# Eight short-row loads issued by ScalarE, two broadcast rows loaded later, one more matmul on zeros, in the opening of a decoder layer

## The chip, the cores and the metric

The kernel runs on one core of a Trainium2 chip. The metric is the device time of one execution in microseconds (us). The median of three timed runs of the kernel before is 606.46 us (606.16 to 607.21).

## The reference, cut to what matters

One decoder layer on x of 256 tokens by 1024 features, float32. Only the opening concerns the change:

```python
h = layer_norm(x, ln_in_g, ln_in_b)
proj = h @ w_in[0] + b_in[0]            # 1024 x 7620, columns go to
# conv (1024) | rnn q, f, i, g (4 x 512) | attention q (1024), latent c (128)
# indexer q (256), k (64), w (4) | three gates (3 x 1024)
y_conv, y_rnn, y_att = conformer_conv(...), hgrn2(...), dsa_attention(...)
h = layer_norm(ALPHA * h + (g0 * y_conv + g1 * y_rnn + g2 * y_att) @ w_out, ln_mix_g, ln_mix_b)
h = layer_norm(ALPHA * h + moe(h), ln_ffn_g, ln_ffn_b)   # 32 experts, top 4, and a shared one
```

The input norm's gain and bias are used twice: for the transposed h that feeds the projection, and for the token-major h that the residual of the first sublayer needs.

## The kernel before, in words

The kernel is written engine by engine; each engine runs its own list in the written order and waits on semaphores. Tokens are two blocks of 128. Weights stream through a ring of six slots of 2 MB. SyncE (SP) issues these loads in the order of the list `stream`: item 0 is the indexer's q columns (1 MB), items 1 and 2 hold the conv input and its gate (2 MB each), items 3 and 4 the attention queries, and so on. From item 6 on SP waits for the PE turn that frees the slot.

The order on each engine in the opening:

- SP (L406 to L441): block 0 of x, the input norm's gain and bias as short rows, two strips of token-major weights for slot 0 (L410, L411), then eight loads of short rows into `prow` (L413, L414, five at L416, L417), then stream item 0 (L418) and the rest (L441).
- ScalarE (ACT, L575 on): block 1 of x, the identity (L576), then the statistics and normalisation of block 1 (L578 to L584), the load of the other constants (L585), and half of the evacuations of the transposed h (L590).
- GpSimd (POOL, L491 on): five loads of small parameters, the powers of -0.5 that serve as reciprocal square roots (L489, L500), then, once stream item 0 is there, the kv gain (L502) and the two rows `gb_in` (the input norm's gain and bias copied to all 128 partitions, 0.5 MB each, L504). After the power for the latent's norm come `ri_bias` (L506), the store of the biases by distance (L509), their skewed reload (L511) and the level masks (L513).
- VectorE (DVE): statistics and normalisation of block 0 (L829 to L836), its half of the transposed h (L843), the token-major outputs of turn 0 (L852 to L868), `conv_in(0)` (L888), then the wait for `gb_in` and the token-major gain and bias on h (L919, L920), with `conv_in(1)` between the two blocks, the top keys of block 0, `conv_in(2)` and `conv_in(3)`, the top keys of block 1, and 19 convolution taps.
- TensorE (PE): nine matmuls on zeros whose result nobody reads (`keep_warm`, L1317, two records each), a transpose of the norm's rows (L1324), two more `keep_warm`, the 8 transposes of h's block 0 (L1298), the transposes of `prow` (L1330) and of the conv taps (L1332) and a small matmul (L1333), the 8 transposes of block 1, and then the projection in turns: turn 0 token-major (L1345), turn 1 the indexer's q (L1304), turn 2 two transposes (L1355), turn 3 the first conv columns, which needs stream items 1 and 2. Turns alternate between PSUM banks 0 and 1, and a turn waits for the evacuation of the one before last.

`prow` is waited for ahead of L1330: `pe.wait_ge(s_par, 16 * 8)`. Block 1 of h is ready when L584 has ended.

Of the kernel before, what the change touches and what calls it, by code (L numbers as in the profile page):

```python
# [32 lines left out]
P = 128  # L33
# [24 lines left out]
COL_AQ, COL_IDX, COL_GATE = 3072, 4096, 4548  # L58
# [14 lines left out]
def build(nc, x, ln_in_g, ln_in_b, w_in, b_in, conv_dw, conv_b, conv_ln_g, conv_ln_b, w_conv_proj,  # L73
# [7 lines left out]
    with ctx:  # L81
# [3 lines left out]
        def sem(name):  # L85
            return ctx.enter_context(nc.semaphore(name))
# [157 lines left out]
        def banks(a, n=1):  # L244
            return ps[:, a:a + n, :].rearrange("p b n -> p (b n)")
# [4 lines left out]
        s_w = [sem(f"weights_in_slot{i}") for i in range(WSLOTS)]; s_un = [sem(f"expert_weights_in_units{2 * i}and{2 * i + 1}") for i in range(NUNIT // 2)]  # L250
# [46 lines left out]
        def strip(w, c0, n=512):  # L297
            return w[:, c0:c0 + n].rearrange("(k p) n -> p k n", p=P)
# [32 lines left out]
        def slot(n, k, w):  # L331
            s = n % WSLOTS
            return ring[:, s * SLOT:s * SLOT + k * w].rearrange("p (k n) -> p k n", k=k)
# [10 lines left out]
        def unit(p, j):  # L344

            return UNITS[(6 * p + j) % NUNIT]
# [12 lines left out]
        def over(eng):  # L359
            eng.wait_ge(s_cnt, 1)  # L360
            return eng.value_load(count[0:1, 0:1], min_val=0, max_val=COUNT_MAX) > CAP
# [3 lines left out]
        prow = fz[:, 0:P]  # L365
# [16 lines left out]
        ssq, crs = small[:, 12:14], small[:, 14:16]  # L382
# [13 lines left out]
        def after_first(eng, s, value, i):  # L396

            if not (isinstance(i, int) and i == 0):
                eng.wait_ge(s, value)
# [4 lines left out]
        @block.sync  # L404
        def _(sp):
            sp.dma_start(h[:, 0, :], x[0, 0:P, :]).then_inc(s_x[0], 16)  # L406
            for i, a in enumerate((ln_in_g, ln_in_b)):
                sp.dma_start(ln_rows[8 * i:8 * i + 8, :], a.rearrange("(m p) -> m p", p=P)).then_inc(s_lnr, 16)
            w0 = slot(0, KD, N_IDX_COLS)
            sp.dma_start(w0[:, :, 0:P], strip(w_in2, COL_IDX, P)).then_inc(s_wc, 16)  # L410
            sp.dma_start(w0[:, :, C_KI:C_QI], strip(w_in2, COL_IDX + 3 * P, 64 + NH_I)).then_inc(s_wc, 16)  # L411

            sp.dma_start(prow[0:32, :], b_in[0, 0:4096].rearrange("(m p) -> m p", p=P)).then_inc(s_par, 16)  # L413
            sp.dma_start(prow[32:56, :], b_in[0, COL_GATE:COL_GATE + 3072].rearrange("(m p) -> m p", p=P)).then_inc(s_par, 16)  # L414
            for r, a in ((56, conv_b), (60, conv_ln_g), (64, conv_ln_b), (68, hgrn_gamma), (72, hgrn_norm_g)):
                sp.dma_start(prow[r:r + 4, :], a[0].rearrange("(m p) -> m p", p=P)).then_inc(s_par, 16)  # L416
            sp.dma_start(prow[76:78, :], b_in[0, COL_IDX + 128:COL_IDX + 384].rearrange("(m p) -> m p", p=P)).then_inc(s_par, 16)  # L417
            sp.dma_start(w0[:, :, C_QI:N_IDX_COLS], stream[0][0]).then_inc(s_w[0], 16)  # L418

            def load_unit(p, j):  # L420
                dst, sem_in = unit(p, j), s_un[(6 * p + j) % NUNIT // 2]
                if j < 4:
                    sp.dma_start(dst.rearrange("p (k n) -> p k n", k=KD // 2),
                                 gu_d[2 * p + j % 2, :, KD // 2 * (j // 2):KD // 2 * (j // 2 + 1), :]).then_inc(sem_in, 16)
                else:
                    sp.dma_start(dst.rearrange("p (f n) -> p f n", f=2), dn_d[2 * p + j - 4]).then_inc(sem_in, 16)

            for n, (src, k, w) in enumerate(stream):
                if n == 0:
                    continue  # L430
                if n == 16:
                    sp.wait_ge(s_on, 1)
                    load_unit(0, 0)
                    load_unit(0, 1)
                if n == 18:
                    sp.wait_ge(s_ot, 1)
                    load_unit(0, 2)
                    load_unit(0, 3)
                if n >= WSLOTS:
                    sp.wait_ge(s_turn, free_at[n - WSLOTS])  # L440
                sp.dma_start(slot(n, k, w), src).then_inc(s_w[n % WSLOTS], 16)  # L441
            for u in (*range(4, 12), 15, 12, 13, 14, *range(16, 6 * NPAIR)):
                p, j = divmod(u, 6)
                if u < NUNIT:
                    if u == 15:
                        sp.wait_ge(s_turn, free_at[15])
                    elif u == 14:
                        sp.wait_ge(s_sdn, 1)
                    elif u % 2 == 0:
                        sp.wait_ge(s_turn, free_at[16 + (u - 4) // 2])  # L450
                else:
                    p_out, j_out = divmod(u - NUNIT, 6)
                    if j_out in (0, 2):
                        sp.wait_ge(s_gh, 2 * p_out + j_out // 2 + 1)
                    elif j_out == 4:
                        sp.wait_ge(s_dn, 2 * (p_out + 1))
                load_unit(p, j)
            sp.wait_ge(s_gh, 2 * (NPAIR - 2))
            for dst, a in ((ffn_gain, ln_ffn_g), (ffn_bias, ln_ffn_b)):
                sp.dma_start(dst, a[0].rearrange("(a n) -> a n", a=1).to_broadcast((P, D))).then_inc(s_gb3, 16)  # L460
            with sp.If(over(sp)):
                sp.wait_ge(s_dn, 2 * NPAIR)

                def load(e):
                    after_first(sp, o_dn, e * 2, e)
                    sp.dma_start(ring[:, 0:SLOT].rearrange("p (k n) -> p k n", k=KD), gu_over[e]).then_inc(o_w, 16)
                    sp.dma_start(ring[:, SLOT:SLOT + 2 * D].rearrange("p (f n) -> p f n", f=2), dn_over[e]).then_inc(o_w, 16)

                load(0)
                with sp.Fori(1, NE) as e:  # L470
                    load(e)
            sp.wait_ge(s_y, 1)
            sp.dma_start(out[0, 0:P, :], h[:, 0, :]).then_inc(s_out, 16)
            sp.wait_ge(s_y, 3)
            sp.dma_start(out[0, P:SEQ, 512:D], h[:, 1, 512:D]).then_inc(s_out, 16)
            sp.wait_ge(s_out, 16 * 3)
# [3 lines left out]
        def _(pool_e):  # L480
            def rows(ap, n):
                return ap.rearrange("(a n) -> a n", a=1).to_broadcast((P, n))
# [3 lines left out]
            def power(t):  # L486
                powers[0] += 1
                pool_e.wait_ge(s_pin, powers[0])
                pool_e.tensor_tensor(t, t, minus_half.to_broadcast((P, t.shape[1])), ALU.pow).then_inc(s_pout, 1)  # L489
# [10 lines left out]
            pool_e.tensor_tensor(rstd[:, 1:2], rstd[:, 1:2], minus_half, ALU.pow).then_inc(s_pout, 1)  # L500
            pool_e.wait_ge(s_w[0], 16)
            pool_e.dma_start(kvg, rows(kv_norm_g[0], 128)).then_inc(s_kv, 16)  # L502
            for i, a in enumerate((ln_in_g, ln_in_b)):
                pool_e.dma_start(gb_in[:, i, :], rows(a, D)).then_inc(s_gb, 16)  # L504
            power(crs)
            pool_e.dma_start(ri_bias, rows(b_in[0, COL_RI:COL_RI + 512], 512)).then_inc(s_rib, 16)  # L506

            pool_e.wait_ge(s_bd, 1)
# [32 lines left out]
            for b in range(TB):  # L541
                power(rstd[:, b:b + 1])
            pool_e.wait_ge(s_fi, 1)
            _, first_places = nc.values_load_multi_w_load_instructions(first_i, engines=(mybir.EngineType.Pool,), min_val=0,
                                                                       max_val=SLOTS_ALL - CAP)
# [13 lines left out]
        def _(act):  # L559
            q = [0]  # L560

            def link(ins):
                q[0] += 1
                ins.then_inc(q_a, 1)
                act.wait_ge(q_a, q[0])
# [8 lines left out]

            act.dma_start(h[:, 1, :], x[0, P:SEQ, :]).then_inc(s_x[1], 16)  # L575
            act.dma_start(consts[:, 0, :], c_f32[:, 0, :]).then_inc(s_id, 16)  # L576
            act.wait_ge(s_x[1], 16)
            link(nc.scalar.activation(ln_scratch, h[:, 1, :], ACT.Copy, accum_out=mv[:, 1, 0:1]))  # L578
            link(nc.scalar.activation(mv[:, 2, 0:1], mv[:, 1, 0:1], ACT.Copy, scale=-1.0 / D))
# [705 lines left out]
        def _(pe):  # L1285
# [8 lines left out]
            def transpose_h(ready, done, b, value, bk):  # L1294

                pe.wait_ge(ready, value)
                for k in range(KD):
                    ins = T.transpose(banks(bk, 2)[:, k * P:(k + 1) * P], h[:, b, k * P:(k + 1) * P], ident)  # L1298
                ins.then_inc(done, 1)
# [16 lines left out]
            def keep_warm():  # L1316
                T.matmul(banks(0)[:, 0:SEQ], zeros[:, 0:P], zeros, start=True, stop=True)  # L1317
# [4 lines left out]
            pe.wait_ge(s_lnr, 32)  # L1322
            pe.wait_ge(s_id, 16)
            T.transpose(banks(1)[:, 0:16], ln_rows[0:16, :], consts[0:16, 0, 0:16]).then_inc(s_lnp, 1)  # L1324
            keep_warm()
            keep_warm()
            transpose_h(s_h0, s_hTp, 0, 1, 2)
            pe.wait_ge(s_par, 16 * 8)
            pe.wait_ge(s_rp, 16 * 3)
# [427 lines left out]
```

## Time and profile before

| what | us |
|---|---|
| median of the timed runs | 606.46 |
| profiled execution, its own time | 603.73 |
| its span, first to last instruction | 601.7 |
| PE busy | 585.4 (97%) |
| VectorE busy | 269.2 (45%) |
| ScalarE busy | 119.4 (20%) |
| GpSimd busy | 41.3 (7%) |

The page cuts the span into 40 slices of 15 us and gives the busy share of each in tenths, the clock granted to TensorE in tenths of full speed, the share of time in which the DMA engines were busy, and what they moved:

```
PE   7999999999999999999999999999999999999993
DVE  2227899869887821311113763343422222222216
PEclk8899999999999999999999999999999999999997
DMA  9997744233300049268074536999999999999921
```

PE is busy nearly always after the first slice. The granted clock is below full speed in the first two slices. A "releaser" in the views is what ended an engine's idle time.

### The profile page before, as it was taken

Reading aid. Unit: us, or ns where it says so; the run is one execution under the profiler, and the core shown is the slowest. Engines: PE = TensorE matmul, PEld = TensorE weight load, DVE = VectorE, ACT = ScalarE, POOL = GpSimd, SP = SyncE. Lnnn points to the kernel's source line nnn. Section 1 sums busy time; section 2 is a strip of 40 time slices with the busy share of each in tenths; the row PEclk is TensorE's granted clock in tenths of the full one; section 3 lists DMA queues with packets and bytes.
Section 4 is the critical chain, followed back from the end, with each engine's and each line's share of the span. In section 5 each row is a group of like instructions: output and inputs, shape, how many; then the busy total and the mean of one; then the engine's idle time right before and its main releaser. Section 6 shows DMA issues by size and latency. Waiting matters only on the chain.

```text
span 601.7 us, 7515 instructions
## 1 busy us (share of the span) xinstructions
PE 585.4 (97%) x3038; PEld 386.5 (64%) x3038; DVE 269.2 (45%) x585; ACT 119.4 (20%) x227; POOL 41.3 (7%) x69
## 2 busy tenths in 40 slices
PE   7999999999999999999999999999999999999993
PEld 5888888856888898888854974544443333333341
DVE  2227899869887821311113763343422222222216
ACT  4121111571412320000001300111111111111110
POOL 3110000000001001100001101101011000000000
PEclk8899999999999999999999999999999999999997
DMA  9997744233300049268074536999999999999921
GB/s 265 375 381 273 279 145 171 105 139 141 140 1 2 1 163 383 101 229 323 1 302 187 211 141 228 406 388 414 418 422 420 422 421 420 423 420 419 422 83 71
DMA packets 39426, 154.29 MB, mean 256 GB/s; under 512 B 3450, under 2 KB 5744, under 8 KB 27104
## 3 DMA queue, kind: packets, MB, share of 16 engines
q1 hardware_dynamic: 37360, 147.92, 63.1%
q0 software_dynamic: 1456, 4.63, 2.2%
q10 hardware_dynamic: 576, 1.25, 0.6%
q8 instruction: 25, 0.41, 0.3%
q14 instruction: 9, 0.07, 0.0%
HBM read 152.73 MB, written 1.06 MB: 256 GB/s over the span
## 4 chain that ended last, share of the span: by engine, by line
PE 85%; DVE 6%; DMA 4%; ACT 3%; SPq 1%; issue 1%; DVEq 0%; ACTq 0%
PE ps L1304 35%; PE ps L1629 18%; PE ps L1645 10%; PE ps L1312 5%; DMA ring<-in_w_in 4%; PE ps L1616 4%; PE ps L1597 3%; PE ps L1544 2%; PE ps L1457 1%; DVE pool L1228 1%; PE ps L1652 1%; PE ps L1679 1%; PE ps L1428 1%; PE ps L1605 1%; PE ps L1563 1%
## 5 line engine op out<-in xcount | busy, mean ns | idle before, releaser
L1304 PE MATMUL ps<-hT,ring 128*128 128x256 f32 x864 | 192.6, 381 | 2.0 <-DMA ring<-in_w_in 1.7
L1304 PEld LDWEIGHTS ps<-hT,ring 128*128 128x128 f32 x864 | 163.1, 190 | 24.8 <-issue 3.2
L1629 PE MATMUL ps<-ring,hT 128*64 128x512 f32 x384 | 84.8, 592 | 0.0
L1629 PEld LDWEIGHTS ps<-ring,hT 128*64 128x64 f32 x384 | 28.0, 137 | 54.4 <-issue 54.4
L1228 DVE SCALAR_TENSOR_TENSOR pool<-pool,ps 128x256 f32<-128x256 f32 x16 | 10.9, 681 | 98.4 <-ACT pool L759 98.4
L1242 DVE TENSOR_TENSOR y_low<-ps,y_high 128x512 fp32r<-128x512 f32 x32 | 22.1, 692 | 60.7 <-ACT y_high L766 60.7
L940 DVE SCALAR_TENSOR_TENSOR pool<-pool 128x256 f32<-128x256 f32 x120 | 47.8, 483 | 0.3
L1304 PE MATMUL ps<-pool,ring 128*128 128x256 f32 x192 | 45.4, 379 | 0.0
L1645 PE MATMUL ps<-ring,consts 128*64 128x512 f32 x192 | 43.9, 598 | 0.4 <-ACT consts L763 0.4
L1304 PEld LDWEIGHTS ps<-pool,ring 128*128 128x128 f32 x192 | 36.5, 190 | 4.9
L1048 DVE SCALAR_TENSOR_TENSOR pool<-pool,ps 128x256 f32<-128x256 f32 x16 | 6.7, 422 | 70.1 <-ACT pool L711 70.1
L552 POOL COPY hT<-pool 128x512 f32 x32 | 19.4, 639 | 203.1 <-PE ps L1629 96.5
L766 ACT CAST y_high<-ps 128x512 fp32r<-128x512 f32 x32 | 18.7, 585 | 67.3 <-PE ps L1645 67.3
L1645 PEld LDWEIGHTS ps<-ring,consts 128*64 128x64 f32 x192 | 12.9, 136 | 24.9 <-issue 24.9
L1629 PE MATMUL ps<-pool,hT 128*64 128x512 f32 x128 | 28.5, 593 | 0.0
L1616 PE MATMUL ps<-y_high,token_of 128*128 128x512 f32 x64 | 28.1, 439 | 0.3 <-DVE y_low L1242 0.3
L1312 PE MATMUL ps<-ring,pool 128*128 128x512 f32 x64 | 27.8, 592 | 0.0
L711 ACT ACTIVATE pool<-ps,params 128x256 f32<-128x256 f32 x24 | 11.3, 471 | 82.3 <-PE ps L1304 82.3
L759 ACT ACTIVATE pool<-ps 128x256 f32<-128x256 f32 x16 | 6.1, 384 | 106.6 <-PE ps L1629 106.6
L1616 PE MATMUL ps<-y_low,token_of 128*128 128x512 f32 x64 | 25.2, 394 | 0.0
L1312 PEld LDWEIGHTS ps<-ring,pool 128*128 128x128 f32 x64 | 12.1, 190 | 14.4 <-issue 14.3
L1629 PEld LDWEIGHTS ps<-pool,hT 128*64 128x64 f32 x128 | 9.1, 137 | 18.5 <-issue 17.7
(287 smaller groups left out, 607.5 us busy)
## 6 DMA issues: line engine op xcount, KB each, us to landing
ring<-in_w_expert_gu SPq DMA_DIRECT2D x48, 1024.0 KB, 11.5
ring<-in_w_in SPq DMA_DIRECT2D x14, 2048.0 KB, 13.4
ring<-in_w_expert_dn SPq DMA_DIRECT2D x24, 1024.0 KB, 10.6
pool<-in_w_expert_gu SPq DMA_DIRECT2D x16, 1024.0 KB, 8.9
pool<-in_w_expert_dn SPq DMA_DIRECT2D x8, 1024.0 KB, 11.4
ring<-in_w_out SPq DMA_DIRECT2D x2, 2048.0 KB, 13.8
ring<-in_w_att_proj SPq DMA_DIRECT2D x1, 2048.0 KB, 7.9
ring<-in_w_conv_proj SPq DMA_DIRECT2D x1, 2048.0 KB, 7.6
```

Of the source, the lines that this page charges most:

```text
L552: pool_e.tensor_copy(xw[p % 2][:, :, e * CAP:(e + 1) * CAP], xT[:, :, bass.ds(first_places[2 * p + e], CAP)]).then_inc(s_xw, 1)
L766: nc.scalar.copy(y_high[:, half * 512:(half + 1) * 512], banks(half)).then_inc(s_yh, 1)
L940: ins = V.scalar_tensor_tensor(conv[:, c, :], src, dw[:, c, k:k + 1], conv[:, c, :], ALU.mult, ALU.add)
L1228: V.scalar_tensor_tensor(hid.rearrange("s (f p) -> s p f", f=2), silu_e.rearrange("s (p f) -> s p f", f=2), slot_info[:, p % 2, 0:1], bank ...
L1242: V.tensor_tensor(y_low[:, half * 512:(half + 1) * 512], banks(half), y_high[:, half * 512:(half + 1) * 512].bitcast(F32), ALU.subtract).t ...
L1304: ins = T.matmul(dst, w[:, k, c0:c0 + m], src[:, k, :], start=(k == 0), stop=(k == nk - 1))
L1312: ins = T.matmul(dst, src[:, k, b * P:(b + 1) * P], w[:, k, c0:c0 + n], start=(k == 0), stop=(k == nk - 1))
L1544: ins = T.matmul(banks(6 + g)[:, f * SEQ + b * P:f * SEQ + (b + 1) * P], w[:, k, (2 * g + f) * P:(2 * g + f + 1) * P], hT[:, k, b * P:(b + ...
L1597: ins = T.matmul(banks(0, 2)[:, k * SEQ:(k + 1) * SEQ], part_[:, c], one_hot[:, b, :], start=(b == 0 and m == 0), stop=(b == 1 and m == 1))
L1616: ins = T.matmul(banks(4 + 2 * b + half), token_of[p % 2][:, b * P:(b + 1) * P], part_[:, half * 512:(half + 1) * 512], start=False, stop= ...
L1629: ins = T.matmul(banks(2)[e * CAP:(e + 1) * CAP, :], xw[p % 2][:, k, e * CAP:(e + 1) * CAP], w[:, k % 4, :], start=(k == 0), stop=(k == KD ...
L1645: ins = T.matmul(banks(half)[e * CAP:(e + 1) * CAP, :], hidT[:, f * P + e * CAP:f * P + (e + 1) * CAP], w[:, f, half * 512:(half + 1) * 51 ...
```

## The change

- The eight loads into `prow` move from SP's list to ACT's list, behind the identity and ahead of ACT's wait for block 1 of x. On SP, stream item 0 now follows directly on the two strips of token-major weights.
- On GpSimd, the two loads of `gb_in` move behind the power for the latent's norm and behind a new wait, `pool_e.wait_ge(s_w[2], 16)`, which is passed when stream item 2 has landed. `ri_bias` and all GpSimd work behind it come after that wait too.
- PE issues three `keep_warm` matmuls behind L1324 instead of two.

```diff
@@ SP
-            sp.dma_start(prow[0:32, :], b_in[0, 0:4096].rearrange("(m p) -> m p", p=P)).then_inc(s_par, 16)
-            sp.dma_start(prow[32:56, :], b_in[0, COL_GATE:COL_GATE + 3072].rearrange("(m p) -> m p", p=P)).then_inc(s_par, 16)
-            for r, a in ((56, conv_b), (60, conv_ln_g), (64, conv_ln_b), (68, hgrn_gamma), (72, hgrn_norm_g)):
-                sp.dma_start(prow[r:r + 4, :], a[0].rearrange("(m p) -> m p", p=P)).then_inc(s_par, 16)
-            sp.dma_start(prow[76:78, :], b_in[0, COL_IDX + 128:COL_IDX + 384].rearrange("(m p) -> m p", p=P)).then_inc(s_par, 16)
             sp.dma_start(w0[:, :, C_QI:N_IDX_COLS], stream[0][0]).then_inc(s_w[0], 16)
@@ GpSimd
             pool_e.dma_start(kvg, rows(kv_norm_g[0], 128)).then_inc(s_kv, 16)
+            power(crs)
+            pool_e.wait_ge(s_w[2], 16)
             for i, a in enumerate((ln_in_g, ln_in_b)):
                 pool_e.dma_start(gb_in[:, i, :], rows(a, D)).then_inc(s_gb, 16)
-            power(crs)
             pool_e.dma_start(ri_bias, rows(b_in[0, COL_RI:COL_RI + 512], 512)).then_inc(s_rib, 16)
@@ ScalarE, between the identity's load and act.wait_ge(s_x[1], 16)
+            (the same eight loads, issued by act)
@@ TensorE
-            keep_warm()
-            keep_warm()
+            for _ in range(3):
+                keep_warm()
             transpose_h(s_h0, s_hTp, 0, 1, 2)
```

## Rows read from the trace of the kernel before

**Rows 1.** Chain of waits, 0 to 60 us: start us, us, what.
```profile
9.58 21.40 DMA ring<-in_w_in
```

**Rows 2.** Timeline, TensorE: start us, us, engine, line, operation, form, count, idle before.
```profile
7.09 1.13 PE L1317 MATMUL ps<-pool 128*128 128x256 f32 x4
8.95 1.09 PE L1298 MATMUL ps<-consts,h 128*128 128x128 f32 x8 [0.74 <-DVE h L836]
11.40 0.39 PE L1330 MATMUL ps<-consts,pool 78*128 78x78 f32 x1 [1.36 <-DMA pool<-in_b_in]
...
13.67 1.97 PE L1298 MATMUL ps<-consts,h 128*128 128x128 f32 x8
15.43 6.85 PE L1345 MATMUL ps<-ring,hT 128*128 128x196 f32 x32
22.11 7.07 PE L1304 MATMUL ps<-hT,ring 128*128 128x256 f32 x32
...
29.02 0.38 PE L1355 MATMUL ps<-consts,pool 128*128 128x128 f32 x2
...
31.07 7.14 PE L1304 MATMUL ps<-hT,ring 128*128 128x256 f32 x32 [1.67 <-DMA ring<-in_w_in]
```

**Rows 3.** Stretches: busy time of PE, PEld, DVE, ACT, POOL, then clock, DMA share, GB/s.
```profile
9.00:10.50 1.50, 1.05 (x8) 0.81 (x8) 0.34 (x2) 0.98 (x2) 0.46 (x1) 1.00 0.69 104
...
11.40:18.20 6.80, 6.79 (x24) 5.32 (x25) 1.50 (x5) 3.15 (x11) 1.64 (x3) 0.50 1.06 387
```

**Rows 4.** Timeline, SP's DMA issues.
```profile
3.01 3.06 SPq L413 DMA_DIRECT2D pool<-in_b_in  x1
6.11 0.39 SPq L414 DMA_DIRECT2D pool<-in_b_in  x1
...
8.53 0.39 SPq L418 DMA_DIRECT2D ring<-in_w_in  x1
```

**Rows 5.** Timeline, ScalarE, its DMA issues as ACTq.
```profile
1.18 0.46 ACTq L576 DMA_DIRECT2D consts<-in_c_f  x1
1.67 1.28 ACT L578 ACT_TABLE_LOAD   x1 [1.67 <-PEq L1748]
5.93 1.06 ACT L578 ACTIVATE pool<-h 128x1024 f32<-128x1024 f32 x1 [2.98 <-DMA h<-in_x]
...
9.82 1.24 ACT L584 ACTIVATE h<-h,mv,rstd 128x1024 f32<-128x1024 f32 x1
9.83 0.33 ACTq L585 DMA_DIRECT2D consts<-in_c_f  x1
```

**Rows 6.** DMA queues from 10.5 to 31 us: packets, MB, share of 16 engines.
```profile
q1 hardware_dynamic: 3402, 5.91, 79.3%
...
q10 hardware_dynamic: 144, 0.39, 4.9%
```

**Rows 7.** Line L441, the one issue that starts at 11.3 us (stream item 3).
```profile
L441 SPq DMA_DIRECT2D ring<-in_w_in x1: 6868/6868/6868, 11.3 to 11.3; - x1
...
DMA to landing us min/median/max: 25.1/25.1/25.1
```

**Rows 8.** DMA issues of the whole span: KB each, us from issue to landing.
```profile
pool<-in_ln_in_b POOLq DMA_DIRECT2D x1, 512.0 KB, 9.9
pool<-in_c_level POOLq DMA_DIRECT2D x1, 512.0 KB, 10.8
```

**Rows 9.** Timeline, VectorE, with the idle time before.
```profile
39.56 1.23 DVE L919 TENSOR_TENSOR h<-h,pool 128x1024 f32<-128x1024 f32 x1 [0.21 <-DVE pool L888]
...
45.89 0.48 DVE L888 SCALAR_TENSOR_TENSOR pool<-ps,params,pool 128x256 f32<-128x256 f32 x1 [3.84 <-ACT pool L628]
...
61.41 0.48 DVE L888 SCALAR_TENSOR_TENSOR pool<-ps,params,pool 128x256 f32<-128x256 f32 x1 [3.67 <-ACT pool L628]
...
104.21 1.23 DVE L955 SCALAR_TENSOR_TENSOR pool<-ps,pool 128x1024 f32<-128x1024 f32 x1 [1.41 <-PE ps L1399]
```

**Rows 10.** Waits of TensorE, whole span: us in total, times, longest.
```profile
PE ps L1304 <- DVEq L993: 0.3, 1, 0.3
```

More of the change, by code:

```diff
@@ L576, in _ @@
             act.dma_start(consts[:, 0, :], c_f32[:, 0, :]).then_inc(s_id, 16)
+            act.dma_start(prow[0:32, :], b_in[0, 0:4096].rearrange("(m p) -> m p", p=P)).then_inc(s_par, 16)
+            act.dma_start(prow[32:56, :], b_in[0, COL_GATE:COL_GATE + 3072].rearrange("(m p) -> m p", p=P)).then_inc(s_par, 16)
+            for r, a in ((56, conv_b), (60, conv_ln_g), (64, conv_ln_b), (68, hgrn_gamma), (72, hgrn_norm_g)):
+                act.dma_start(prow[r:r + 4, :], a[0].rearrange("(m p) -> m p", p=P)).then_inc(s_par, 16)
+            act.dma_start(prow[76:78, :], b_in[0, COL_IDX + 128:COL_IDX + 384].rearrange("(m p) -> m p", p=P)).then_inc(s_par, 16)
             act.wait_ge(s_x[1], 16)
```

## The prediction

> **What bounds the kernel now.** I began with the page's slices: PE is busy almost everywhere, so only its idle time and slow-clock time can be won. Its waits are few. The chain of waits then shows where the opening is held: from 9.58 us on it is one transfer, stream item 2, which lands 21.40 us later at 30.98 [rows 1]. PE starts turn 3 at 31.07 after 1.67 us of idle time on that transfer [rows 2]. That is the meeting point of two paths, and both must get shorter for the time to move by more than 1.67 us.
>
> The PE path: zeros until 8.22, 0.74 us idle, the transposes of block 0 until 10.04, 1.36 us idle until `prow` has landed, then L1330 at 11.40, block 1's transposes at 13.67, turn 0 at 15.43, turn 1 at 22.11, turn 2 at 29.02 until 29.40 [rows 2]. From 11.40 to 18.20 the granted clock is 0.50, the lower of the two levels (1.2 GHz instead of 2.4), right behind the two gaps [rows 3]. PE was busy through that stretch, so the low level costs about half of it.
>
> The transfer path: SP's eight row loads hold item 0 back from 3.01 to 8.53 [rows 4]. From 9.0 to 10.5 the DMA engines move only 104 GB/s, against 387 GB/s in the full stretch behind it [rows 3]: the strips of slot 0 are through and item 0 has only just been issued. Afterwards q1 carries the stream, while the two `gb_in` rows of GpSimd's queue take 1.05 MB of the same engines before item 2 is in [rows 6, 8].
>
> **The change part by part.** *The stream without the eight rows.* Item 0 can be issued at 3.01 instead of 8.53. It will stall as L413 did for 3.06 us [rows 4], and perhaps longer because it is much larger; even at 8 us it would be ahead of the gap. The gap is worth 1.5 us x (387 - 104) / 387 = 1.1 us, so what q1 did from 10.5 on begins at 9.4.
>
> *`gb_in` behind item 2.* Item 3 lands at 11.3 + 25.1 = 36.4, or 5.4 us behind item 2 [rows 1, 7], and is 2.10 MB: 0.388 MB per us when the stream has the engines mostly to itself. From 10.5 to 31 us q1 moved 5.91 MB and q10 0.39 MB [rows 6]. The kv gain adds 0.07 MB. Without `gb_in`, `ri_bias` and their slow start this takes 6.37 / 0.388 = 16.4 us, so item 2 lands at 9.4 + 16.4 = 25.8 instead of 30.98. Items 0, 1 and 2 are only 5.24 MB of the 5.91; the rest is item 3 running ahead on engines that were done sooner. If that unevenness came from `gb_in` alone, it goes too, and item 2 lands at 24.1. I take 25.8, the spread as it was, and keep 24.1 as the other end.
>
> *The rows on ScalarE.* ACT has issued the identity at 1.64 [rows 5]. Seven of the row loads took SP 6.11 to 8.53, 2.42 us; the eighth without a stall is like L414, 0.39 plus 0.04 between [rows 4]. ACT is through at 1.64 + 2.9 = 4.5, the table load of 1.28 us then ends at 5.8, and ACT's first real work begins at 5.93, when block 1 of x lands [rows 5]. So they are free, hidden by that wait, with 0.1 us to spare. Would a full queue stall ACT as it stalled SP? L585 at 9.83 was issued in 0.33 us [rows 5] while SP's queue was full of stream items, item 3 alone needing 6.87 us to issue [rows 7]. So I take no stall; the other end is SP's own total, 5.5 us with its stall, which makes ACT 2.5 us late. Now PE starts on `prow` at 11.40 [rows 2], 2.9 us after the last issue; 4.5 + 2.9 makes 7.4, ahead of PE's 10.04, and with twice the 2.9 us, among item 0's rows, it would be 10.3 and cost PE 0.3. Behind the ACT list nothing else moves: block 1 is ready at 11.06 [rows 5].
>
> *The matmul on zeros.* Four records took 1.13 us of which the last 0.4 is the tail of one; two more add some 0.45 us. PE ends its zeros at 8.7 instead of 8.22, and block 0's transposes still start at 8.95 [rows 2]: nothing is late, 0.3 us is idle instead of 0.74. Its cost is nothing as long as VectorE's L836 releases PE later than 8.7; without that cover it costs at most the 0.45.
>
> *The PE path, summed.* L1330 follows the transposes at 10.04 instead of 11.40; the gaps of 0.74 and 1.36 us are then 0.3 and about 0, and I take the clock to stay at full level. The small work took 13.67 - 11.40 = 2.27 us at half clock, so 1.13 at full: block 1's transposes at 11.2, just behind 11.06. Their distance to turn 0, 1.76 us, becomes 0.88: turn 0 at 12.05. Turn 1 needed 6.91 us for 32 records of 256 columns at full level, 216 ns each, so turn 0's 32 records of 196 columns take 32 x 216 x 196 / 256 = 5.3 us: turn 1 at 17.4, turn 2 at 24.3, PE free at 24.7 instead of 29.40 [rows 2]. That is 4.7 us, of which 1.4 is the gap of 1.36 and the rest the clock.
>
> *The meeting point.* PE is free at 24.7, item 2 is there at 25.8; turn 3 starts at 25.8 instead of 31.07, a gain of 5.3 us. The ends of this sum are 24.7 (6.3 us, item 2 early) and 26.9 (4.2 us, the gap in the stream not closed).
>
> *`gb_in`'s users.* Issued at 25.8 and 26.4 and landing 9.9 us after the issue of the second as before [rows 8], the rows are there at 36.3; by the slowest 512 KB load, 10.8 us, at 37.2. VectorE asks for them 5.3 us earlier than its 39.56 [rows 9], at 34.3, so it waits 2 to 3 us. Queued behind that wait are the gain and bias on h, `conv_in(1)` and the top keys. VectorE idled 3.84 us before `conv_in(1)` and 3.67 before `conv_in(3)`, both on ScalarE's sigmoid and so on PE's turns [rows 9]; these absorb it. The margin is 34.3 + 3.84 + 3.67 = 41.8; then there is 1.41 us before the logits at 104.21 [rows 9], and only behind that does PE wait (it already waits 0.3 for VectorE at L993 [rows 10]). On GpSimd `ri_bias`, the distance biases and the masks come some 2 us later than before; the first use of the distance biases is at 104 us. Cost: nothing. The remaining chain is PE's own, and SP's later loads are released by PE's turns, so the 5.3 us travel to the end.
>
> Against the profiled execution this makes 603.73 - 5.3 = 598.4. That execution stands 2.7 us below the median of the timed runs, and so I carry the difference over: 606.46 - 5.3 = 601.2.
>
> The Trainium skill has a rule against the first part: "DMA: Bandwidth & Descriptors", section "Issuing engines are not separate DMA queues", says that transfers from all engines interleave on the same 16 DMA engines, and that issuing from several saves only issue time, usually small beside the transfer. By that rule the gap of the second rival stays, at its price; the low row at 9.0 us rather shows issue time that the transfers did wait for.
>
> **The rivals.**
>
> *The clock falls all the same.* PE's stretch from 8.95 on is short transposes and tiny matmuls, and 0.3 us of gap is left; if the level falls near 10 and stays down for 6.8 us as before, PE keeps only the earlier start. Small work 10.04 to 12.3, turn 0 at 14.1, half clock still through the first 2.8 us of turn 0 as before: free at 28.0, 1.4 earlier. With the 1.67 us of idle time that is 3.0 us: 603.4. For it: the fall came while PE was mostly busy. Against: it came right behind two gaps that go.
>
> *The gap in the stream stays.* Item 0 is issued earlier but its descriptors wait for room until the strips are through. Item 2 then lands 1.1 us later, at 26.9: 4.2 us, 602.3.
>
> *ScalarE pays, moderately.* With 5.5 us of issuing, stall included, ACT's statistics start 2.5 us late, block 1 is ready at 13.6, PE idles from 11.2 and the low level, 6.8 us from PE's restart at 13.6, runs to 20.4, 2.2 us longer than now, costing 1.1. PE is free at 30.4, 0.7 before turn 3's start now: 605.8, within the limit of no change.
>
> *ScalarE pays more: the other side.* If the issues on ACT stall twice as L413 did once, the last ends 5.5 + 3.06 = 8.6 us after 1.64, at 10.2. ACT's work starts at 11.5, 5.6 us late; block 1 is ready at 16.7; PE's transposes of it start 3.0 us later than now, and the low level reaches to 23.5 through 5.0 us of turn 0 instead of 2.8, another 1.1. PE is free at 33.5 against 31.07: 608.9. It decides from the point where block 1's transposes start at about 14.3; from 15.5 on the loss is over 0.2%. For it: such a stall exists. Against: ACT's queue holds only block 1 of x and the identity, and L585.
>
> *The saving is swallowed later* by VectorE: `gb_in` landing at 41.8 + 1.41 + 5.3 = 48.5, 22 us after its second issue, gives 606.5, no change. Nothing in the rows lands so late.
>
> **How the numbers follow.** Forecast 0.64 (4.5 to 6.3 us); clock 0.14; gap stays 0.08; moderate 0.06; slower 0.04; swallowed 0.04. A change of 0.2%, 1.2 us, is what can be told from none. Faster: 0.64 + 0.14 + 0.08 and a third of the moderate case, 0.88; same: the rest of it, the swallowed case and 0.01 of others, 0.08; slower 0.04. The range goes from 600.0 (6.3 us, and a little of the runs' own spread) to 604.9, past the clock case; beyond are the moderate, slower and swallowed cases, 0.14, and a tail below.
>
> **What would show it.** In the changed kernel's profile: SP begins item 0's issue near 3.0, with no stretch under 200 GB/s between 9 and 15; ACT's eight issues end by 4.6 and its first ACTIVATE starts near 5.9; no idle time on `prow`, and a granted clock of 1.00 from 11.4 to 18.2; turn 0 near 12.1 and turn 1 near 17.4; turn 3 near 25.8, released by the stream; VectorE waiting 2 us for `gb_in` near 36 with no PE wait behind it. The prediction is wrong if the clock still falls, if ACT's first ACTIVATE is later than 6.5, or if a PE wait above 1 us stands anywhere behind turn 3.

## The result, and the profile after

The changed kernel takes 599.42 us (median of four runs, 599.29 to 599.62) against 606.31 for the kernel before on the same chip (603.71 to 607.21). The ratio is 0.9892, 95% interval 0.9871 to 0.9912: 6.9 us faster. The forecast was 601.2, range 600.0 to 604.9. The direction was forecast, the time lies 0.6 us below the range, and the gain is 6.9 instead of 5.3 us.

The profiled executions tell another size than the timed ones. Between them the span went from 601.7 to 597.0 us, 4.7 less, and the execution's own time from 603.73 to 599.53, 4.2 less. What the profiles do not show is the remaining 2.2 of the 6.9 us, and the experiments are about them.

An execution's time is longer than its span. Where SP issues the row loads, the difference was 1.9 to 2.1 us in all 96 executions recorded with the runs below, the kernel before among them; where ScalarE issues them, it was 2.3 to 2.6 us in 19 of 43 (the changed kernel's own four counted), the profiled one of the changed kernel among them, and 2.0 to 2.1 in the others. What happens in these 0.5 us lies outside the span, and no trace shows it. Where it matters below, spans are compared.

TensorE's timeline after, to be read against [rows 2]; the columns are the same:

```profile
6.92 1.56 PE L1318 MATMUL ps<-pool 128*128 128x256 f32 x6
9.12 1.09 PE L1299 MATMUL ps<-consts,h 128*128 128x128 f32 x8 [0.64 <-DVE h L837]
10.40 0.29 PE L1331 MATMUL ps<-consts,pool 78*128 78x78 f32 x1 [0.19 <-DMA pool<-in_b_in]
...
12.64 5.47 PE L1346 MATMUL ps<-ring,hT 128*128 128x196 f32 x32
17.95 7.07 PE L1305 MATMUL ps<-hT,ring 128*128 128x256 f32 x32
24.86 0.38 PE L1356 MATMUL ps<-consts,pool 128*128 128x128 f32 x2
26.37 7.14 PE L1305 MATMUL ps<-hT,ring 128*128 128x256 f32 x32 [1.13 <-DMA ring<-in_w_in]
```

Turn 0 starts 2.8 us earlier and lasts 5.47 us instead of 6.85; PE is free at 25.24 instead of 29.40 and waits 1.13 us for stream item 2. Turn 3 starts at 26.37, 4.70 us earlier than 31.07, and the span is shorter by just that: nothing in the span was lost or won behind it.

Two stretches of the same kernel, against [rows 3] (busy time of PE, PEld, DVE, ACT, POOL, then clock, DMA share, GB/s), and the chain of waits against [rows 1]:

```profile
9.00:10.50 1.50, 1.19 (x9) 0.96 (x9) 0.23 (x2) 0.77 (x5) 0.55 (x1) 1.00 1.15 291
11.40:18.20 6.80, 6.80 (x44) 6.46 (x43) 1.71 (x6) 3.55 (x12) 0.59 (x1) 1.00 1.06 385
...
8.88 17.41 DMA ring<-in_w_in
```

The hole in the transfers is mostly closed (291 GB/s instead of 104, with 387 behind it in [rows 3]), the clock is 1.00 where it was 0.50, and item 2 lands at 8.88 + 17.41 = 26.29 instead of 30.98.

What GpSimd's queue moved from 9 us to the landing of item 2, before and after (packets, MB, share of 16 engines):

```profile
q0 software_dynamic: 432, 1.39, 17.8%
...
q0 software_dynamic: 32, 0.07, 1.1%
```

So 1.32 MB left the way of item 2: `gb_in` (1.05 MB) and `ri_bias` (0.26 MB), which is issued behind the new wait too. At the 0.388 MB per us of the prediction these bytes are an estimated 3.4 us.

ScalarE's timeline after, against [rows 5], and the first row of VectorE behind the wait for `gb_in`, against [rows 9]:

```profile
1.67 0.45 ACTq L573 DMA_DIRECT2D pool<-in_b_in  x1
2.15 0.65 ACTq L574 DMA_DIRECT2D pool<-in_b_in  x1
...
4.86 0.28 ACTq L577 DMA_DIRECT2D pool<-in_b_in  x1
...
6.47 1.06 ACT L579 ACTIVATE pool<-h 128x1024 f32<-128x1024 f32 x1
...
35.25 1.23 DVE L920 TENSOR_TENSOR h<-h,pool 128x1024 f32<-128x1024 f32 x1 [0.60 <-DMA pool<-in_ln_in_b]
```

The eight issues take from 1.67 to 5.14, 3.5 us where 2.9 was expected, without a long stall; the first ACTIVATE is 0.54 us later than before. VectorE waits 0.60 us for `gb_in`.

### The profile page after: what moved, and what is told of

It is laid out like the page before. It is cut to its first block, busy times and chain, and to the rows that moved or that the text cites. A ratio compares the mean times of both kernels' runs of the same rounds, so it can differ in the third digit from the quotient of the medians.

```text
span 597.0 us, 7519 instructions
## 1 busy us (share of the span) xinstructions
PE 582.5 (98%) x3040; PEld 384.0 (64%) x3040; DVE 269.1 (45%) x585; ACT 119.3 (20%) x227; POOL 41.4 (7%) x69
## 4 chain that ended last, share of the span: by engine, by line
PE 85%; DVE 6%; DMA 3%; ACT 3%; SPq 1%; issue 1%; DVEq 0%; ACTq 0%
PE ps L1305 35%; PE ps L1630 18%; PE ps L1646 10%; PE ps L1313 5%; PE ps L1617 4%; DMA ring<-in_w_in 3%; PE ps L1598 3%; PE ps L1545 2%; PE ps L1458 1%; DVE pool L1229 1%; PE ps L1653 1%; PE ps L1680 1%; PE ps L1429 1%; PE ps L1606 1%; PE ps L1564 1%
## 5 line engine op out<-in xcount | busy, mean ns | idle before, releaser
L712 ACT ACTIVATE pool<-ps,params 128x256 f32<-128x256 f32 x24 | 11.3, 471 | 82.3 <-PE ps L1305 82.3
```

## The experiments

Three theories were put to the chip. A: the kernel before has a spread from run to run that has nothing to do with this stretch. B: in its usual executions the early low clock level (11.4 to 18.2 in the profiled one) lasts longer. C, formed after the first four runs: in its usual executions PE waits idle for item 2 and then does turn 3 at the low level; the profiled one had its low level earlier, reached turn 3 late, waited only 1.67 us and was spared.

**The kernel before, once more** (x1). No edit.

> The kernel before, unchanged. Theory A (a spread of whole runs that has nothing to do with the opening): the times scatter between 603.7 and 607.2 with the same mean granted clock, 0.989, in each. Theory B (the low clock level of the opening lasts longer in some executions): the executions near 606.3 show a lower mean clock than the 0.989 of the profiled one at 603.7, by about 0.004 (2.6 us of loss are 5.2 us more at half level, 0.5 x 5.2 / 602), and a span longer by the same 2.6 us.

Measured: 605.9 us (603.88 to 606.82, 12 runs). The profiled execution, at 605.13 the third fastest of the twelve, looks different from the first one:

```profile
11.35 0.29 PE L1330 MATMUL ps<-consts,pool 78*128 78x78 f32 x1 [1.06 <-DMA pool<-in_b_in]
...
13.66 7.08 PE L1345 MATMUL ps<-ring,hT 128*128 128x196 f32 x32
...
27.49 0.38 PE L1355 MATMUL ps<-consts,pool 128*128 128x128 f32 x2
30.89 8.68 PE L1304 MATMUL ps<-hT,ring 128*128 128x256 f32 x32 [3.01 <-DMA ring<-in_w_in]
...
13.50:16.90 3.40, 3.40 (x13) 3.40 (x12) 1.36 (x4) 2.10 (x7) 1.65 (x3) 0.50 1.05 392
30.60:34.00 3.40, 3.12 (x7) 2.52 (x8) 0.33 (x2) 1.66 (x2) 1.38 (x2) 0.50 1.05 386
```

The timeline first, then two stretches. PE arrives 1.5 us earlier than in [rows 2] and so waits 3.01 us instead of 1.67; turn 3 starts at the same time but takes 8.68 us instead of 7.14, at a clock of 0.50. Both profiled executions have a mean clock of 0.989 (the granted clock averaged over the whole execution), and some 6.8 us at the low level in this stretch. In the first all of it lies ahead of the wait for item 2, where PE had time to spare; here half lies behind the wait, which makes turn 3 1.54 us longer, and the execution takes 605.13 instead of 603.73. The 27 executions of before measured beside the first four kernels go with their mean clock:

```
mean clock   executions   us
0.985         4           606.7 to 607.1
0.987, 0.988 16           605.9 to 608.1
0.989        2            605.3, 606.4
0.990        1            603.0
0.992        3            605.5 to 605.8
0.993        1            603.6
```

So the time goes with the clock, against A, though not strictly, as where the low level falls matters too. The first profile, at 603.73, belongs to an unusual execution: 2 of the 27 are under 605. B had expected the usual ones 0.004 below 0.989 and they are 0.001 to 0.002 below; it saw the clock but placed the loss in the wrong stretch, as the next run shows. No execution of this kernel at its usual 606 us was profiled, so for those the place of the low level is inferred.

**Zeros in the two early gaps** (x2).

```diff
-            keep_warm()
-            keep_warm()
+            for _ in range(3):
+                keep_warm()
             transpose_h(s_h0, s_hTp, 0, 1, 2)
+            for _ in range(3):
+                keep_warm()
```

> The kernel before with PE's two early gaps filled by matmuls on zeros: three behind L1324 instead of two, and three more between the transposes of block 0 and the prow transpose. No load is moved, so stream item 2 still lands at 31.0 in the profile. Theory A and the prediction's sum: the clock stays high, PE is free near 26 instead of 29.4 and waits 4.9 us for item 2 instead of 1.67, and the time is the same as before within 0.2%. Theory B: the profiled turn 3 still starts at 31.1, but the median falls by about 2.6 us to 603.7, because no execution can have the long low stretch any more; the spread of the runs falls under 0.5 us.

Measured: 606.12 us (605.23 to 606.63), ratio to before 0.9997 (0.9986 to 1.0009). Three stretches, and turn 3 from the timeline (30 of its records are in the queried stretch):

```profile
12.00:24.00 12.00, 12.00 (x67) 10.82 (x66) 4.33 (x18) 2.56 (x9) 3.44 (x6) 1.00 1.02 363
30.00:36.00 6.00, 5.13 (x12) 4.18 (x13) 0.00 (x0) 0.61 (x1) 0.00 (x0) 0.50 1.05 377
36.00:37.00 1.00, 1.00 (x5) 0.83 (x5) 0.00 (x0) 0.00 (x0) 0.00 (x0) 0.84 1.02 354
...
30.87 9.40 PE L1304 MATMUL ps<-hT,ring 128*128 128x256 f32 x30 [4.78 <-DMA ring<-in_w_in]
```

The early low level is gone and not a microsecond is won: PE waits 4.78 us and has the low level in turn 3. It lasts until about 36.3 here, so some 5.4 us of work ran at half speed, an estimated 2.7 us of loss; this profiled execution, at 606.29, is close to the median. B expected 603.7 and falls; A's number came out, for a reason that is not A's.

**Only the row loads on ScalarE** (x3). The edit is the SP and the ScalarE part of the change.

> Only the eight row loads moved to ScalarE. Prediction's sum: the stream's hole of 1.1 us closes, item 2 lands at 29.9, gb_in still in front of it; PE is free near 25 and waits some 5 us; turn 3 at 29.9, gain 1.2 us in the profile. Theory A: the timed median 605.3. Theory B: the clock stays high if the gap of 1.36 us was its cause, and the median is 602.5, 3.8 us below before.

Measured: 604.52 us (604.09 to 605.74), ratio 0.9971 (0.9962 to 0.9981). Two rows of its timeline and chain:

```profile
30.59 8.53 PE L1304 MATMUL ps<-hT,ring 128*128 128x256 f32 x32 [5.53 <-DMA ring<-in_w_in]
...
9.46 21.03 DMA ring<-in_w_in
```

Item 2 lands at 30.49, only 0.5 us earlier than in [rows 1], not 1.1. Between 9 us and that landing q1 moved 6.32 MB, 0.26 more than the 6.06 of before in its own stretch, so more of item 3 went ahead of it; why is not shown, and y2 below, with the same loads, lands item 2 earlier. PE's saving became idle time, 5.53 us, with the low level behind it. The median lies between A's 605.3 and B's 602.5 and bears out neither.

**Only `gb_in` moved** (x4). The edit is the GpSimd part of the change.

> Only gb_in moved behind stream item 2. Prediction's sum: item 2 lands at 26.9 but PE is free only at 29.4, as before with its low clock from 11.4 to 18.2; turn 3 at 29.5, gain 1.6 us, no wait for a transfer any more. Theory A: median 604.8. Theory B: PE's path is now the only one, so the long low stretch shows in full: profiled executions differ by 2.6 us or more and the median is no better than 604.8.

Measured: 602.21 us (600.77 to 603.32, 6 runs), ratio 0.9933 (0.9918 to 0.9948). Turn 3 in its timeline:

```profile
28.00 7.14 PE L1305 MATMUL ps<-hT,ring 128*128 128x256 f32 x32 [1.85 <-DMA ring<-in_w_in]
```

The profiled execution, 600.77 us, had no early low level at all, though its gap of 0.86 us ahead of `prow` was still there; item 2 came at 27.91 and the wait of 1.85 us was followed by a full-speed turn 3. The runs at a mean clock of 0.992 or 0.993 took 600.8 to 601.5, those at 0.989 or 0.990 took 602.9 to 603.3. Both theories expected at best 604.8, because both took the first profile's PE path (free at 29.4) for the usual one.

**Zeros in the wait as well** (x2's edit and this one: y1).

```diff
+            for _ in range(11):
+                T.matmul(banks(2)[:, 0:SEQ], zeros[:, 0:P], zeros, start=True, stop=True)
             arrived(pe, 1)
             arrived(pe, 2)
             for c in range(4):
```

> The kernel with zeros in the two early gaps, and 11 more matmuls on zeros into PSUM bank 2 between turn 2 and turn 3, so that PE is busy while it waits for stream item 2. No load is moved; item 2 lands at 30.8. Theory C (the idle wait for item 2 makes the clock fall in turn 3, and that is what the timed runs of before have and the profiled one at 603.7 had not): no stretch under 1.00 from 30 to 44 us, turn 3 lasts 7.1 us instead of 8.7 to 9.4, and the median is 603.2, 2.9 us below before. Theory A (a spread of whole runs that has nothing to do with the clock here): no change, 606.1.

Measured: 604.0 us (603.86 to 604.33, 9 runs), ratio 0.9971 (0.9959 to 0.9983).

```profile
26.15 4.91 PE L1360 MATMUL ps<-pool 128*128 128x256 f32 x22
31.27 7.14 PE L1304 MATMUL ps<-hT,ring 128*128 128x256 f32 x32 [0.21 <-issue]
...
30.00:44.00 14.00, 13.79 (x65) 11.82 (x65) 3.17 (x3) 1.57 (x3) 2.68 (x3) 1.00 1.04 381
...
L441 SPq DMA_DIRECT2D ring<-in_w_in x1: 1348/1348/1348, 9.7 to 9.7; - x1
DMA to landing us min/median/max: 21.4/21.4/21.4
```

No transfer was moved, turn 3 starts even 0.2 us later than in [rows 2], and the median is 2.0 us below before (605.96 in this comparison) with a spread of 0.5 us instead of 3.5. All nine executions have a mean clock of 0.994 to 0.996. With x2, at 606.12 without the zeros in the wait, as its control, this shows that the low clock behind the idle wait costs the kernel with x2's edit some 2 us. The kernel before has the same median as x2, and so the same cost is the likely one there. Theory C holds; its 603.2 was 0.8 too low. Some 0.4 of that is item 2, which landed at 31.2 in this execution (the last two rows: issued at 9.7, 21.4 us to the landing) and not at the 30.8 expected; the zeros, through at 31.06, did not delay turn 3.

**The two moves with the clock kept high.** y2 is x3 with 12 matmuls on zeros in the wait; z1 is x2 with `gb_in` moved and 4 in the wait.

> Only the row loads on ScalarE, and 12 matmuls on zeros in the wait for item 2 (5.5 us of idle time without them). Theory C: 602.7 us: the row loads alone are worth only what item 2 lands earlier, 0.3 to 0.5 us, the rest of their 1.6 us in the median was clock. Prediction's sum: the row loads are worth 1.1 us by the hole in the stream, 602.1 us.

Measured: 602.97 us (602.7 to 605.09, 11 runs), ratio 0.9954 (0.9942 to 0.9966). Two executions, at 604.5 and 605.1, still had a mean clock of 0.991; the other nine had 0.994 or 0.995. The zeros, turn 3 and item 2:

```profile
25.00 5.35 PE L1358 MATMUL ps<-pool 128*128 128x256 f32 x24
30.18 7.07 PE L1304 MATMUL ps<-hT,ring 128*128 128x256 f32 x32
...
L436 SPq DMA_DIRECT2D ring<-in_w_in x1: 1779/1779/1779, 8.9 to 8.9; - x1
DMA to landing us min/median/max: 20.7/20.7/20.7
```

Item 2 landed at 29.6 in this execution, 1.6 us ahead of y1's 31.2 and 0.9 ahead of x3's with the same loads. The 12 zeros ran past it and held turn 3 back until 30.18, some 0.5 us. So theory C's 602.7 came near, but its reason, a landing only 0.3 to 0.5 us earlier, did not come out here, and 603.0 is too high a measure of what the rows alone leave.

> Only gb_in moved behind stream item 2, with zeros in the two early gaps and 4 more in the wait, so that the clock can't fall. With the runs y1 (nothing moved, 604.0) and y2 (rows moved, 603.0) and the changed kernel (both, 599.4), all at a mean clock of 0.994 or more, it completes the table of the two moves without the clock. If the moves add up: 604.0 - 3.6 = 600.4. If the hole in the stream only pays once gb_in is out of the way: item 2 at 27.9 as in x4, turn 3 at 28.0, 600.8 us, so gb_in alone is worth 3.2 us and the rows behind it 1.4.

Measured: 600.83 us (600.55 to 601.22, 4 runs), ratio 0.9908 (0.9892 to 0.9925); turn 3 at 27.97, with item 2 there at 27.6, so that the zeros cost some 0.3 us here too. With the high clock the four corners are, in median us and, in the second table, the landing of item 2 in the profiled execution,

```
                        gb_in early    gb_in behind item 2
row loads on SP         604.0 (y1)     600.8 (z1)
row loads on ScalarE    603.0 (y2)     599.4 (changed kernel)

landing of item 2
row loads on SP         31.2           27.6
row loads on ScalarE    29.6           26.3
```

By the medians `gb_in` is worth 3.2 us alone and 3.6 behind the rows; the rows 1.0 alone and 1.4 behind `gb_in`. The corners come from different chips: against the repetition of the changed kernel on z1's chip (z2, 599.73) the rows are worth 1.1, not 1.4. The landings give 3.6 and 3.3 for `gb_in`, close to the 3.4 estimated from its bytes with `ri_bias`'s, and 1.6 and 1.3 for the rows. They come from one execution each, and x3's 30.5 beside y2's 29.6 shows how far a landing can differ with the same loads. Whether the two moves are worth more together than alone can't be told at this size.

**Two matmuls on zeros instead of three in the changed kernel** (y3).

```diff
-            for _ in range(3):
-                keep_warm()
+            keep_warm()
+            keep_warm()
```

> The changed kernel with two matmuls on zeros behind L1325 instead of three. Prediction's sum: PE's gap ahead of block 0's transposes grows from 0.64 to 1.1 us, nothing is late, 599.4 us as the changed kernel, unless the clock falls again on that gap. If it falls (rival of the prediction), PE is free 2 to 3 us later than 25.2, item 2 is no longer the last, and turn 3 starts near 28: some executions at 601 to 602 and a median above 600. Theory C: the third matmul matters only through such executions.

Measured: 599.56 us (599.19 to 600.42, 5 runs). The third matmul is worth nothing in the median. Two of the five executions, 600.34 and 600.42, had a mean clock of 0.992, a value that none of the changed kernel's eight runs has; with five runs that is a hint, not a finding. The profiled execution did not have the wider gap that was expected: its first nine zeros took 6.97 us instead of 5.63, and block 0's transposes followed the others without idle time.

**The other constants later too** (y4).

```diff
-            act.dma_start(consts[:, 1:7, :], c_f32[:, 1:7, :]).then_inc(s_con, 16)
 ...
             evac(1, [(qiT[:, 0, :], col(B_QI)), (qiT[:, 1, :], col(B_QI + 1))], s_qk)
+            act.dma_start(consts[:, 1:7, :], c_f32[:, 1:7, :]).then_inc(s_con, 16)
```

> The changed kernel with the 0.39 MB load of the other constants issued by ScalarE behind the evacuation of turn 1 (near 26 us) instead of at 10.4. If item 2 is bound by the bytes ahead of it, it lands 0.39 / 0.388 = 1.0 us earlier, at 25.3, where PE is free at 25.24: turn 3 at 25.4, 598.5 us. The constants land near 32.5, ahead of VectorE's 34.2. If the landing is set by something else (the slowest of the 16 engines), no change. If the constants come later than 34, VectorE waits and takes it from its 3.5 us of slack: no change in the end.

Measured: 599.1 us (598.76 to 599.49, 5 runs), 0.3 to 0.6 us below the changed kernel's two medians.

```profile
25.99 7.14 PE L1305 MATMUL ps<-hT,ring 128*128 128x256 f32 x32 [0.91 <-ACTq L609]
```

Turn 3 is 0.38 us earlier than in the changed kernel, not 1.0, and waits for another thing: L609 is ScalarE freeing PSUM bank 1 behind turn 1. Item 2 was issued at 9.2 and landed 16.3 us later, near 25.5, 0.8 us earlier than in the changed kernel. So most of the 1.0 came, but the transfer is no longer last.

**The changed kernel again, and with two zeros in its wait** (z2, z3).

> The changed kernel, unchanged, as the measure for z3 on the same chip: 599.4 us, spread under 0.5 us, mean clock 0.995, since its wait for item 2 is 1.1 us and no fall follows it. If executions near 600.4 show up, they carry a clock of 0.992, as two of the kernel with only two zeros behind L1325 did.

Measured: 599.73 us (599.28 to 599.87), mean clocks 0.993 to 0.995.

```diff
+            for _ in range(2):
+                T.matmul(banks(2)[:, 0:SEQ], zeros[:, 0:P], zeros, start=True, stop=True)
             arrived(pe, 1)
```

> The changed kernel with two more matmuls on zeros in its wait of 1.1 us for item 2. Theory C (the clock falls only behind long waits): nothing is left to win, 599.4 us within 0.2 us. If the short wait still cost clock in some executions, the median falls by 0.3 us or more.

Measured: 599.11 us (598.86 to 599.42). The profiles of both have turn 3 at 26.15 and 26.14 and lasting 7.14 us, so the profiled executions show no clock to win. The medians of four runs each differ by 0.6 us, but not in the span: its medians are 597.15 and 597.05. All four runs of z2 took 2.4 to 2.6 us more than their span and those of z3 2.0 to 2.1. So the difference is that of the time outside the span, and the short wait cost no clock that these runs show; whether the zeros have to do with the other is not known.

## Why the prediction was right and wrong

*The meeting point of two paths.* Right: turn 3 waits for item 2 before and after, and its start moved by 4.70 us where 5.3 was forecast, the span by the same 4.7. x2 shows the point from the other side: PE's path alone shorter wins nothing, and what it saves becomes idle time. Wrong: that the transfers alone can win no more than 1.67 us. That was the wait of one execution; in x4, where only a transfer was moved, turn 3 starts at 28.00, 3.1 us earlier, as PE was free at 26.15 in that execution and not at 29.40.

*The transfers.* Item 2 landed at 26.29, 0.5 us later than the 25.8 taken. Some 0.4 of it is the stretch from 9.0 to 10.5, which still ran at 291 GB/s: 1.5 x (387 - 291) / 387. The spread over the DMA engines, taken as it was, was about right: 6.01 MB on q1 from 9 us to the landing against 6.06 before. The rival with the open gap had item 2 at 26.9 and fell. The 1.1 us of the hole fit the 1.0 to 1.6 of the corners; x3's profiled execution alone had 0.5. The Trainium skill's "DMA: Bandwidth & Descriptors", section "Issuing engines are not separate DMA queues", says that issuing from several engines saves only issue time, which is usually small beside the transfer. The trace agrees that it is small beside the 3.2 to 3.6 us of `gb_in`. It was not nothing here: SP issued item 0 at 3.14 instead of 8.53, and the transfers, which had run at 104 GB/s behind the late issue, then ran at 291.

*The rows on ScalarE.* Mis-sized: 3.5 us of issuing instead of 2.9. The wait for block 1 of x left 0.1 us of slack as forecast, and the excess came out as 0.54 us of delay; the first ACTIVATE at 6.47 is just inside the limit of 6.5 that the prediction had set, and block 1 was ready at 11.59 instead of 11.06. No stall like SP's L413 came, so both cases of ScalarE paying fell. The delay cost nothing in the span, since PE was free 1.0 us ahead of item 2. Not foreseen were the 0.5 us that 19 of 43 executions with the rows on ScalarE spend outside the span.

*The zeros, and the clock on PE's path.* The third matmul was hidden as said (0.64 us of idle time left instead of 0.3, as the zeros began 0.17 us earlier and block 0 came 0.17 us later). The clock stayed at full level, turn 0 came at 12.64 for 12.05, turn 1 at 17.95 for 17.4, PE free at 25.24 for 24.7: the 0.5 us is the start of the transposes (9.12, and 0.19 us for `prow`) and ScalarE's delay.

*`gb_in`'s users.* Right in kind: the second row landed 8.1 us after its issue (in the list of DMA issues) instead of 9.9, VectorE waited 0.6 us instead of 2 to 3, and PE's later waits are as before, none longer than 0.4 us.

*The step that failed* is the last of the sum, "and so I carry the difference over". The 2.7 us between the profiled execution of before and the median of its timed runs were taken as a constant that the change would keep. They were not: y1 takes 2.0 us from the median without moving any load, and the changed kernel has 599.53 in its profile and 599.42 in its median. The profile showed the PE path of an unusual execution, with an early low level, a late arrival at turn 3 and a short wait behind which the clock held. In x1's PE comes to turn 3 1.5 us earlier, waits 3 us and pays 1.5 us at the low level; that the usual executions at 606 do the same or more is inferred from their times and from y1. The change shortened that wait to 1.1 us and so took this cost too. I had asked of the early low level only what it costs on PE's path, never what PE's clock does behind the wait for item 2. The Trainium skill has the mechanism in "TensorE: Matmul & The Clock Gate", section "HAM oscillation — how this bites in real kernels": a wait for a transfer lets the clock fall, and the next work starts cold. x1 agrees, with 8.68 us for a turn of 7.14; the first profile did not show it. Of the 6.9 us some 2.0 are clock behind the wait (before to y1), 3.2 `gb_in` with `ri_bias` (y1 to z1), 1.1 to 1.4 the rows (z1 to the changed kernel), and nothing measurable the third matmul. The 0.3 us and more that are missing from 6.9 are of the size by which the median of the kernel before differed between the comparisons, 605.96 to 606.71. None of the signs that the prediction had named for being wrong came. They all looked into the profile, and the step that failed lay between the profile and the timed runs.

From the timed runs alone I could have seen it: three runs at 606.16 to 607.21 beside a profiled execution at 603.73 were a gap wider than the runs' own spread. With nothing carried over the sum gives 598.4. Of the 1.0 us to the measured 599.42, 0.6 is that turn 3 began at 26.37 and not at 25.8; the rest is not traced further.

## What to carry to other kernels

When the profiled execution is faster than all timed runs, ask which wait or clock level differs in them before carrying the difference over as a constant; an idle wait of TensorE can cost its own length and then slow work behind it. Filling PE's gaps early on only lengthened the wait at the next transfer here: move the transfers first, or fill that wait too, but with zeros that end before the transfer lands. Loads that are needed late should be issued behind the one that the critical engine waits for; here 1.3 MB moved that way was worth more than the earlier issue of the stream.

## What the runs showed of the hardware

The same program has its low clock level in different places from one execution to the next: 11.4 to 18.2 us in the first profile, 13.5 to 16.9 and 30.6 to 34 in x1, and none there in x4. The first nine matmuls on zeros took from 5.63 us (changed kernel) to 7.01 us (x4). Behind idle waits of 3.01, 4.78 and 5.53 us (x1, x2, x3) turn 3 ran partly at the low level; in the profiled executions with waits of 1.13, 1.67 and 1.85 us (changed kernel, before, x4) it did not.

ScalarE issued the same row loads more slowly than SP: 0.65 us for the 24 rows of L574, against 0.39 us for L414 in [rows 4]. SP's queue, with the 1 MB item 0 in place of the rows, stalled 3.43 us at that place instead of 3.06, while ScalarE's issues beside it did not.
